# SSD chunks of a hybrid decoder trunk cut into five parts, with the next chunk's front issued between this chunk's tail and attention

## The chip, the cores and the metric

The kernel runs on the 8 cores of one Trainium2 chip. Each core takes two of the sixteen sequences and works alone; the cores exchange nothing. A core has a matmul engine (TensorE, PE), which reads SBUF and writes PSUM, a vector engine (VectorE, DVE), an activation engine (ScalarE, ACT), a third elementwise engine (GpSimd, POOL) and a queue that only starts transfers (SyncE, SP). Every engine works off its own list of instructions in the order in which the program wrote them; semaphores between the lists carry the dependencies. PSUM has eight banks of 512 f32 columns. The metric is device microseconds of the slowest core.

## The reference

Two layers, each with one input projection, three groups of heads and one output projection (cut):

```python
for i in range(DEPTH):
    h = rmsnorm(x, norm_w[i])
    x = x + hybrid_mixer(h, w_in[i], ...)
return rmsnorm(x, final_norm_w)

# hybrid_mixer
proj = h @ w_in
z, xbc, dt, q, k, v, conf = _split(proj, IN_SPLITS)
xbc = silu(causal_depthwise_conv(xbc, conv_w, conv_b))       # 4 taps
y = ssd_chunked(xs, dtp, A, Bs, Cs) + d_skip[:, None] * xs    # chunks of 128 tokens
y_ssd = gated_group_rmsnorm(y, z_ssd, ssd_norm_w, SSD_GROUPS)
y_attn = swa_gqa_sinks(qh, kh, vh, sinks) * silu(z_attn)      # window of 128
c = causal_depthwise_conv(ca * sigmoid(cg), dw_w, dw_b)       # 31 taps
y_conf = silu(layernorm(c, ln_w, ln_b)) * silu(z_conf)
return concatenate([y_ssd, y_attn, y_conf], -1) @ w_out
```

In `ssd_chunked` a chunk needs `L = exp(segment sums of dt*A)`, `M = (C B^T) * L`, the product `M @ xdt` inside the chunk, `C @ state * exp(a_cs)` from the state before it, and then the state is multiplied by the chunk's decay and gets the chunk's own `B^T (xdt * decay)`. So chunk j+1 needs chunk j only through the state.

## The kernel before, in words

A core works through eight supertiles of 512 tokens, four to a sequence, and in each through both layers: 16 passes of `layer_pass`. In a pass the norm, the x/B/C projection with its short convolution, k, v, dt and two thirds of the gates come first. Then come four chunks of 128 tokens, each `ssd_chunk(l, j)` and then `attn_chunk(l, j)`, and at the end LayerNorm statistics and the output projection. A pass that begins a sequence (supertiles 0 and 4, so 4 of the 16 passes) is called a first pass here: its chunk 0 has no state and only half of the attention's key blocks. The other 12 are called regular.

Order: there is no scheduler. `Sched.add` records operations as the Python code calls them, and `emit` gives each engine its own in that order, with a wait wherever an earlier operation of another engine touches the same region. A PSUM region is rounded to whole banks, so one bank's readers and writers wait for each other.

Filler: q, one third of the gates, the GLU and the 31-tap convolution are units of PE work in a queue `fq` (20 units of 8 matmuls, 4 of 31). `fill(budget)` first issues the evacuations of the units in flight (on ACT, or DVE for the GLU product) and then takes units while the budget lasts and one of the banks 0 and 1 is free. A unit's matmuls therefore wait until the evacuation of the bank's last unit is done, wherever that stands in ACT's or DVE's list.

`ssd_chunk` before, for chunk j:
- the front: ten transposes `ps<-identb,xbcT` into banks 7 and 6; ACT copies `xs_tm` and `B_tm`; DVE `xdt`; POOL `xsD` (named `st` in the rows); `C B^T` (`ps<-xbcT`) and the sums (`ps<-ahl,ugo`) into bank 6; DVE `cbTm`; ACT `ea`; `fill(8)`; eight matmuls `ps<-X,ugo` into banks 2 to 5; two ACT exponentials `LT`; POOL `build_X(j+1)` (four `X<-ahl,ugo`); `fill(16)`; DVE `xdd` and `LT<-LT,cbTm`
- the middle: 16 matmuls `ps<-xdt,LT` into banks 6 and 7, the state's `ps<-Sbf,xbcT` into 2 and 3, the new state's `ps<-xdd,B_tm` into 4 and 5; `fill(40)`, which takes two units of 8 or one of 31
- the tail: DVE `ytmp`, `ybuf` (twice), `S<-S,ps`; POOL `S<-S,ea`; ACT `Sbf`; DVE `ybuf<-ybuf,gz`; ACT squares with accumulation (`junk<-ybuf`), Ln and Exp (`gss`); DVE `yssd` (two halves); eight transposes `ps<-identb,yssd` into bank 2; DVE `hy<-ps,pv`

`attn_chunk`: up to eight matmuls of q k^T and mask (`ps<-qT,kT`, `ps<-nmb,identb`) into banks 2 to 5, ACT exponentials `PT`, `fill(8)`, 16 matmuls `ps<-v,PT` into banks 6 and 7, `fill(8)`, DVE `den`, reciprocal, `oa`, `yat`, four transposes `ps<-identb,yat` into bank 2, ACT copy `hy<-ps`.

ACT holds one set of function tables at a time. Exp and Ln, Exp and Tanh, and Silu are in three sets here; a change puts an `ACT_TABLE_LOAD` ahead of the next function. Squares and copies run with any set.

Of the kernel before, what the change touches and what calls it, by code (L numbers as in the profile page):

```python
# [160 lines left out]
class Builder:  # L161
# [478 lines left out]
    def ssd_chunk(self, l, j, first):  # L640
# [9 lines left out]
        for b in range(8):  # L650
            self.tr(psb[:, 7, b * 128:(b + 1) * 128], xbcT[:, b, cs])
        for g in range(2):
            self.tr(psb[:, 6, 512 + g * 128:512 + (g + 1) * 128], xbcT[:, 8 + g, cs])
        self.cp(self.xs_tm, psb[:, 7, :], eng="act")
        dtb = V(dt_j, [[1, 16], [0, 64]])
        self.tt(V(self.xdt, [[64, 16], [1, 64]]), V(self.xs_tm, [[64, 16], [1, 64]]), dtb, ALU.mult)
        self.cp(self.B_tm, psb[:, 6, 512:768], eng="act")
        Db = V(bv[:, 32:33], [[1, 16], [0, 64]])
        self.tt(V(self.xsD, [[64, 16], [1, 64]]), V(self.xs_tm, [[64, 16], [1, 64]]), Db, ALU.mult,
                eng="pool")  # L660
        if STOP == "E1":
            return
        for g in range(2):
            self.mm(ps[:, 6, g * 128:(g + 1) * 128], xbcT[:, 8 + g, cs], xbcT[:, 10 + g, cs])
        Ub = V(self.U_b, [[0, 2], [1, 128]])
        for hl in range(2):
            a_hl = self.ahl[:, hl, j * 16:(j + 1) * 16]
            self.mm(ps[:, 6, 384:400], self.U_b, a_hl, start=(hl == 0), stop=(hl == 1))
        for hl in range(2):
            a_hl = self.ahl[:, hl, j * 16:(j + 1) * 16]  # L670
            self.mm(ps[:, 6, 400:416], self.ones_b, a_hl, start=(hl == 0), stop=(hl == 1))
        self.tt(V(self.cbTm, [[128, 2], [1, 128]]), V(ps[:, 6, 0:1], [[128, 2], [1, 128]]), Ub, ALU.mult)
        self.act(self.ea, ps[:, 6, 384:416], AF.Exp)
        self.fill(8)
        if STOP == "E2":
            return
        for hh in range(2):
            for q in range(2):
                for hl in range(2):
                    self.mm(ps[:, 2 + 2 * hh + q, :], self.G_b, self.X[:, hh, hl, q * 512:(q + 1) * 512],  # L680
                            start=(hl == 0), stop=(hl == 1))
            self.act(self.LT[:, hh * 1024:(hh + 1) * 1024],
                     V(ps[:, 2 + 2 * hh, 0:1], [[1, 1024]]), AF.Exp)
        if j + 1 < NCH:
            self.build_X(j + 1)
        self.fill(16)
        dte = V(self.LT[:, 127:128], [[128, 16], [0, 64]])
        self.tt(V(self.xdd, [[64, 16], [1, 64]]), V(self.xdt, [[64, 16], [1, 64]]), dte, ALU.mult)
        LT4 = V(self.LT, [[1024, 2], [128, 8], [1, 128]])
        cb4 = V(self.cbTm, [[128, 2], [0, 8], [1, 128]])  # L690
        self.tt(LT4, LT4, cb4, ALU.mult)
        if STOP == "E4":
            return
        for hd in range(16):
            self.mm(ps[:, 6 + hd // 8, (hd % 8) * 64:(hd % 8 + 1) * 64],
                    self.LT[:, hd * 128:(hd + 1) * 128], self.xdt[:, hd * 64:(hd + 1) * 64])
        if not first:
            for g in range(2):
                self.mm(ps[:, 2 + g, :], xbcT[:, 10 + g, cs], self.Sbf[:, g * 512:(g + 1) * 512])
        for g in range(2):  # L700
            self.mm(ps[:, 4 + g, :], self.B_tm[:, g * 128:(g + 1) * 128],
                    self.xdd[:, g * 512:(g + 1) * 512])
        self.fill(40)
        ybuf, ytmp = self.ybuf, self.ytmp
        yd = V(ps[:, 6, 0:1], [[1, 1024]])
        if not first:
            eab = V(self.ea[:, 0:1], [[1, 16], [0, 64]])
            self.tt(V(ytmp, [[64, 16], [1, 64]]), V(ps[:, 2, 0:1], [[64, 16], [1, 64]]), eab, ALU.mult)
            self.tt(ybuf, yd, ytmp, ALU.add)
        else:  # L710
            self.cp(ybuf, yd, eng="dve")
        self.tt(ybuf, ybuf, self.xsD, ALU.add)
        snew = V(ps[:, 4, 0:1], [[1, 1024]])
        if not first:
            cdb = V(self.ea[:, 16:17], [[1, 16], [0, 64]])
            S3 = V(Sst, [[64, 16], [1, 64]])
            self.tt(S3, S3, cdb, ALU.mult, eng="pool")
            self.tt(Sst, Sst, snew, ALU.add)
        else:
            self.cp(Sst, snew, eng="dve")  # L720
        self.cp(self.Sbf, Sst, eng="act")
        if STOP == "E6":
            return
# [194 lines left out]
```

How the kernel before makes its waits and increments, by code:

```python
    def emit(self, stack):  # L87
# [27 lines left out]
            eng = engs[en]  # L115
            w = waited[en]
            req = {}
            for d in op["deps"]:
                s, v = sig[d]
                key = id(s)
                if key not in req or req[key][1] < v:
                    req[key] = (s, v)
            for key, (s, v) in req.items():
                if w.get(key, 0) < v:
                    eng.wait_ge(s, v)
                    w[key] = v
            if op["dma"]:
                if en not in dsems:
                    dsems[en] = [newsem("d" + en) for _ in range(self.NDSEM)]
                    dcount[en] = 0
                k = dcount[en]
                dcount[en] = k + 1
                s = dsems[en][k % self.NDSEM]
                need = 16 * (k // self.NDSEM)
                if need > 0 and w.get(id(s), 0) < need:
                    eng.wait_ge(s, need)
                    w[id(s)] = need
                inst = op["fn"](eng)
                inst.then_inc(s, 16)
# [4 lines left out]
                if i in needed:  # L144
                    if en not in cur_sem or cur_cnt[en] >= self.SEM_LIMIT:
                        cur_sem[en] = newsem(en)
                        cur_cnt[en] = 0
                    cur_cnt[en] += 1
                    inst.then_inc(cur_sem[en], 1)
                    sig[i] = (cur_sem[en], cur_cnt[en])
        sp = engs["sp"]
        for key, (s, v) in dma_final.items():
            if waited["sp"].get(key, 0) < v:
                sp.wait_ge(s, v)
```

## Time and profile before

| what | us |
|---|---|
| median of 2 runs (4954.82 to 4959.59) | 4957.2 |
| the profiled execution's own time | 4960.3 |
| its span, slowest core (the others 4929.5 to 4953.9) | 4959.3 |
| PE busy, 65% of the span | 3248.1 |
| DVE busy, 34% | 1685.1 |
| ACT busy, 33% | 1651.0 |
| POOL busy, 18% | 907.9 |

The profiled execution is one run of the program on all cores, and the page shows its slowest core, number 6. A filler unit of eight matmuls of 512 columns takes 1.89 us when the engine's granted clock is at its upper level of 2.4 GHz, and seven of them took 3.10 us at 1.2 GHz, so that the time of a unit tells the level. All 16 passes look alike: their chunk loops differ by tenths of a microsecond, apart from first and regular passes.

### The profile page before, as it was taken

The page shows a single profiled execution, that of the slowest core. Times are in us where ns is not written, and L with a number is a line of the kernel's source. Part 1 is how long each engine was busy: PE and PEld are TensorE (multiplying, and loading weights), DVE is VectorE, ACT ScalarE, POOL GpSimd, SP SyncE. Part 2 cuts the span into 40 slices and gives each one's busy share as a digit, 9 for nine tenths or more (in the row PEclk, how much of TensorE's full clock was granted, in tenths as well). Part 3 has the DMA queues.
Part 4 walks back from the last instruction along what each step waited for, and adds up shares of the span by engine and source line. Part 5 has one row for each costly group of instructions (what it writes and reads, how often), then busy time and mean ns, then how long its engine had stood idle before and what let it go on. Part 6 is the DMA issues. An engine that isn't in the chain of part 4 may idle for free.

```text
span 4959.3 us, 48058 instructions; the slowest of 8 cores (4929.5 to 4959.3 us)
## 1 busy us (share of the span) xinstructions
PE 3248.1 (65%) x16025; PEld 1438.6 (29%) x16328; DVE 1685.1 (34%) x2507; ACT 1651.0 (33%) x2617; POOL 907.9 (18%) x465
## 2 busy tenths in 40 slices
...
GB/s 112 123 131 134 68 102 68 80 74 102 77 78 127 51 89 48 134 79 68 111 68 77 68 102 77 106 106 68 102 60 85 77 94 85 68 136 40 85 63 77
DMA packets 60335, 434.05 MB, mean 88 GB/s; under 512 B 7296, under 2 KB 7296, under 8 KB 15744
## 3 DMA queue, kind: packets, MB, share of 16 engines
...
## 4 chain that ended last, share of the span: by engine, by line
PE 47%; DVE 20%; ACT 11%; issue 8%; another core or an unknown queue 7%; DMA 5%; POOL 2%; DVEq 0%; ACTq 0%; POOLq 0%; SPq 0%
PE ps L272 43%; PE ps L277 3%; ACT junk L292 3%; DVE LT L296 3%; DVE hy L296 2%; DMA ring<-wbf 2%; DVE xdd L296 2%; ACT L292 2%; DVE ybuf L296 2%; POOL X L296 2%; ACT LT L292 2%; DVE cv L296 1%; DMA y<-xo 1%; DVE S L296 1%
## 5 line engine op out<-in xcount | busy, mean ns | idle before, releaser
L272 PE MATMUL ps<-hT,ring 128*128 128x512 bf16 x3600 | 976.3, 420 | 182.6 <-DMA ring<-wbf 143.5
L296 POOL TENSOR_TENSOR X<-ahl,ugo 128x1024 bf16<-128x1024 bf16 x256 | 587.2, 2323 | 1773.4 <-DVE ahl L317 1764.3
L272 PEld LDWEIGHTS ps<-hT,ring 128*128 128x128 bf16 x3712 | 388.7, 106 | 687.5 <-issue 350.4
L272 PE MATMUL ps<-ring,hy 128*128 128x512 bf16 x2016 | 518.4, 419 | 92.4 <-DVE hy L296 87.0
L272 PE MATMUL ps<-ring,hT 128*128 128x512 bf16 (+1 forms) x2012 | 415.3, 363 | 44.4 <-DMA ring<-wbf 38.8
L277 PE MATMUL ps<-identb,hy 128*128 128x128 bf16 x512 | 64.7, 305 | 568.7 <-DVE hy L300 568.7
L272 PE MATMUL ps<-cin,ring 128*128 128x512 bf16 x1922 | 431.3, 379 | 3.6
L292 ACT ACT_TABLE_LOAD x241 | 309.2, 1283 | 251.2 <-PE ps L272 142.0
L296 POOL TENSOR_TENSOR st<-xs_tm,bv 128x1024 f32<-128x1024 bf16 x64 | 165.6, 2588 | 1152.8 <-ACT B_tm L315 1152.8
L272 PEld LDWEIGHTS ps<-ring,hy 128*128 128x128 bf16 x2048 | 215.8, 106 | 387.9 <-issue 202.2
L277 PE MATMUL ps<-identb,yssd 128*128 128x128 bf16 x512 | 60.8, 283 | 333.6 <-DVE yssd L300 333.4
L315 ACT CAST xbcin<-ps 128x512 bf16<-128x512 f32 x192 | 112.9, 588 | 454.8 <-PE ps L272 454.8
L272 PEld LDWEIGHTS ps<-ring,hT 128*128 128x128 bf16 x2048 | 189.8, 102 | 254.7 <-issue 104.3
L296 DVE TENSOR_TENSOR xdd<-xdt,LT 128x1024 bf16<-128x1024 bf16 x64 | 136.5, 2133 | 373.2 <-ACT LT L292 373.2
L272 PEld LDWEIGHTS ps<-cin,ring 128*128 128x128 bf16 x1984 | 190.3, 97 | 229.0
L292 ACT ACTIVATE junk<-xt 128x1024 bf16<-128x1024 f32 x96 | 101.4, 1056 | 401.8 <-DMA xt<-x 296.6
L315 ACT CAST Sbf<-S 128x1024 bf16<-128x1024 f32 x76 | 79.2, 1042 | 455.2 <-DVE S L296 352.5
L277 PEld LDWEIGHTS ps<-identb,hy 128*128 128x128 bf16 x512 | 53.2, 141 | 583.3 <-issue 583.3
L317 DVE COPY xtail<-xbcin 128x3 bf16<-128x3 bf16 x192 | 33.1, 172 | 551.4 <-ACT xbcin L315 551.4
L272 PE MATMUL ps<-qT,kT 64*128 64x512 bf16 x248 | 148.6, 599 | 90.0 <-DVE hy L296 90.0
L272 PE MATMUL ps<-xbcin,ring 128*128 128x512 bf16 x751 | 194.8, 380 | 1.1
L292 ACT ACTIVATE LT<-ps 128x1024 bf16<-128x1024 f32 x128 | 125.8, 1021 | 204.8 <-PE ps L272 204.8
...
## 6 DMA issues: line engine op xcount, KB each, us to landing
...
```

The source lines that it names most:

```text
L272: self.S.add("pe", lambda e: e.matmul(out, lhsT=lhsT, rhs=rhs, start=start, stop=stop), reads=[lhsT, rhs], writes=[out])
L277: self.S.add("pe", lambda e: e.transpose(out, in_, ident), reads=[in_, ident], writes=[out])
L292: self.S.add("act", lambda e: e.activation(out=out, in_=in_, func=func, **kw), reads=rd, writes=wr)
L296: self.S.add(eng, lambda e: e.tensor_tensor(out=out, in0=in0, in1=in1, op=op), reads=[in0, in1], writes=[out])
L315: self.S.add("act", lambda e: e.copy(out, in_), reads=[in_], writes=[out])
L317: self.S.add(eng, lambda e: e.tensor_copy(out, in_), reads=[in_], writes=[out])
```

## The change

`ssd_chunk` gets a fifth argument and is cut into five parts, and `layer_pass` calls the parts of two chunks alternately: the tail of chunk j in two parts, and the front of chunk j+1 in two parts, its PE, ACT and POOL part ahead of the second half of the tail, its four DVE products ahead of attention j. The middle of chunk j+1 stands behind attention j. No operation is added or taken away in the program, no buffer is added, and POOL's list is the same as before.

```diff
         for j in range(NCH):
-            self.ssd_chunk(l, j, first=(seq_start and j == 0))
+            self.ssd_chunk(l, j, fst(j), "tail_a")
+            if j + 1 < NCH:
+                self.ssd_chunk(l, j + 1, fst(j + 1), "front_pe")
+            self.ssd_chunk(l, j, fst(j), "tail_b")
+            if j + 1 < NCH:
+                self.ssd_chunk(l, j + 1, fst(j + 1), "front_dve")
             self.ensure(["q0", "q1", "q2", "q3", "za%d" % j])
-            self.attn_chunk(l, j, first=(seq_start and j == 0))
+            self.attn_chunk(l, j, first=fst(j))
+            if j + 1 < NCH:
+                self.ssd_chunk(l, j + 1, fst(j + 1), "mid")
...
+        if part == "front_pe":
...
+            self.cp(self.xs_tm, psb[:, 7, :], eng="act")
+            self.cp(self.B_tm, psb[:, 6, 512:768], eng="act")
...
+            self.act(self.ea, ps[:, 6, 384:416], AF.Exp)
+            self.fill(8)
...
+                self.act(self.LT[:, hh * 1024:(hh + 1) * 1024],
+                         V(ps[:, 2 + 2 * hh, 0:1], [[1, 1024]]), AF.Exp)
+            if j + 1 < NCH:
+                self.build_X(j + 1)
+            self.fill(16)
+        elif part == "front_dve":
...
+        elif part == "mid":
...
+            self.fill(40)
+        elif part == "tail_a":
...
+            self.cp(self.Sbf, Sst, eng="act")
+        elif part == "tail_b":
+            self.tt(ybuf, ybuf, self.gz[:, j, 0:1024], ALU.mult)
```

Ahead of the loop stand `front_pe`, `front_dve` and `mid` of chunk 0, in the old order. The bodies of the parts are the old lines; only `xdt` and `cbTm` (both on DVE) have moved behind the rest of the front.

PE's list in the first pass, from the transposes of chunk 1's front to those of its tail, before:

```order
L277 MATMUL ps<-identb,xbcT 128x128 x10
L272 MATMUL ps<-xbcT 128x128 x2
L272 MATMUL ps<-ahl,ugo 128x16 x4
L272 MATMUL ps<-hT,ring 128x512 x8
L272 MATMUL ps<-X,ugo 128x512 x8
L272 MATMUL ps<-hT,ring 128x512 x8
L272 MATMUL ps<-ring,hT 128x512 x8
L272 MATMUL ps<-xdt,LT 128x64 x16
L272 MATMUL ps<-Sbf,xbcT 128x512 x2
L272 MATMUL ps<-xdd,B_tm 128x512 x2
L272 MATMUL ps<-hT,ring 128x512 x16
L277 MATMUL ps<-identb,yssd 128x128 x8
```

and now, from the middle of chunk 1 to the transposes of its tail; the ten `xbcT` transposes and what follows are chunk 2's:

```order
L272 MATMUL ps<-xdt,LT 128x64 x16
L272 MATMUL ps<-Sbf,xbcT 128x512 x2
L272 MATMUL ps<-xdd,B_tm 128x512 x2
L272 MATMUL ps<-hT,ring 128x512 x16
L277 MATMUL ps<-identb,xbcT 128x128 x10
L272 MATMUL ps<-xbcT 128x128 x2
L272 MATMUL ps<-ahl,ugo 128x16 x4
L272 MATMUL ps<-hT,ring 128x512 x8
L272 MATMUL ps<-X,ugo 128x512 x8
L272 MATMUL ps<-hT,ring 128x512 x8
L272 MATMUL ps<-ring,hT 128x512 x8
L277 MATMUL ps<-identb,yssd 128x128 x8
```

The next chunk's front, with its three units of filler, now stands between the middle and the `yssd` transposes of this chunk's tail.

ACT's list at the same place, from the state's copy of chunk 1 on (`sig` and `gz` are evacuations of filler), before:

```order
L315 CAST Sbf<-S 128x1024
L292 ACTIVATE junk,gss<-ybuf 128x512 x2
L292 ACTIVATE gss<-gss 128x2 x2
L292 ACTIVATE sig<-ps 128x512
L292 ACTIVATE PT<-ps 128x512 x4
L292 ACTIVATE sig<-ps 128x512
L315 COPY hy<-ps 128x4x128
L315 COPY xs_tm<-ps 128x1024
L315 COPY B_tm<-ps 128x256
L292 ACTIVATE ea<-ps 128x32
L292 ACTIVATE LT<-ps 128x1024 x2
```

and now:

```order
L315 CAST Sbf<-S 128x1024
L315 COPY xs_tm<-ps 128x1024
L315 COPY B_tm<-ps 128x256
L292 ACTIVATE ea<-ps 128x32
L292 ACTIVATE sig<-ps 128x512
L292 ACTIVATE LT<-ps 128x1024 x2
L292 ACTIVATE sig<-ps 128x512
L292 ACTIVATE junk,gss<-ybuf 128x512 x2
L292 ACTIVATE gss<-gss 128x2 x2
L292 ACTIVATE gz<-ps 128x512
L292 ACTIVATE PT<-ps 128x512 x4
```

The tail's squares (`junk,gss<-ybuf`) stood right behind the state's copy `Sbf`; now `xs_tm`, `B_tm`, `ea` and both `LT` of the next chunk and two evacuations stand between them, and `xs_tm` stands behind `Sbf` and no longer behind the attention's copy `hy`.

DVE's list from the end of chunk 1's tail through its attention, before:

```order
L296 TENSOR_TENSOR hy<-ps,pv 128x8x128
L309 SCALAR_TENSOR_TENSOR cin<-sig,ps 128x512
L296 TENSOR_TENSOR den<-ps,bv 128x8
L771 RECIPROCAL den<-den 128x8
L296 TENSOR_TENSOR oa<-ps,den 128x512
L296 TENSOR_TENSOR yat<-oa,gz 128x512
L296 TENSOR_TENSOR xdt<-xs_tm,dts 128x1024
L296 TENSOR_TENSOR cbTm<-ps,ugo 128x256
L309 SCALAR_TENSOR_TENSOR cin<-sig,ps 128x512
L296 TENSOR_TENSOR xdd<-xdt,LT 128x1024
L296 TENSOR_TENSOR LT<-LT,cbTm 128x2048
```

and now:

```order
L296 TENSOR_TENSOR hy<-ps,pv 128x8x128
L296 TENSOR_TENSOR xdt<-xs_tm,dts 128x1024
L296 TENSOR_TENSOR cbTm<-ps,ugo 128x256
L296 TENSOR_TENSOR xdd<-xdt,LT 128x1024
L296 TENSOR_TENSOR LT<-LT,cbTm 128x2048
L309 SCALAR_TENSOR_TENSOR cin<-sig,ps 128x512
L296 TENSOR_TENSOR den<-ps,bv 128x8
L781 RECIPROCAL den<-den 128x8
L296 TENSOR_TENSOR oa<-ps,den 128x512
L296 TENSOR_TENSOR yat<-oa,gz 128x512
```

The four products of the next chunk, which stood behind `yat`, now stand between `hy` and `den`, and the evacuation `cin` of a filler unit stands behind them.

## Rows read from the trace of the kernel before

**Rows 1.** Waits: engine, line, releaser: us in total, times, longest us

```profile
PE ps L277 <- DVE yssd L300: 333.4, 64, 7.0
...
PE ps L272 <- ACT B_tm L315: 125.0, 64, 3.6
```

**Rows 2.** Stretches: us, busy per engine (instructions), granted clock PEclk, DMA

```profile
3381.00:3391.00 10.00, 7.98 (x23) 2.69 (x25) 2.39 (x4) 3.87 (x6) 0.00 (x0) 0.50 0.00 1
3392.00:3399.00 7.00, 4.81 (x37) 2.58 (x37) 3.91 (x7) 2.29 (x5) 2.38 (x1) 1.00 0.01 2
```

**Rows 3.** Timeline of PE: start, us, operation, idle before; regular pass, chunk 1

```profile
3369.70 0.63 PE L272 MATMUL ps<-xdt,LT 128*128 128x64 bf16 x16 [3.18 <-DVE LT L296]
...
3383.82 0.58 PE L272 MATMUL ps<-qT,kT 64*128 64x512 bf16 x1 [1.48 <-DVE hy L296]
...
3388.39 3.10 PE L272 MATMUL ps<-hT,ring 128*128 128x512 bf16 x7 [0.22 <-issue]
3391.33 0.65 PE L272 MATMUL ps<-v,PT 128*128 128x66 bf16 x16
3391.82 1.89 PE L272 MATMUL ps<-hT,ring 128*128 128x512 bf16 x8
3394.36 0.38 PE L277 MATMUL ps<-identb,yat 128*128 128x128 bf16 x4 [0.65 <-DVE yat L296]
```

**Rows 4.** Timeline of ACT, same pass, chunks 1 and 2

```profile
3362.06 1.94 ACT L292 ACTIVATE LT<-ps 128x1024 bf16<-128x1024 f32 x2 [1.41 <-PE ps L272]
3363.89 0.60 ACT L292 ACTIVATE sig<-ps 128x512 f32<-128x512 f32 x1
...
3376.10 1.04 ACT L315 CAST Sbf<-S 128x1024 bf16<-128x1024 f32 x1 [7.60 <-DVE S L296]
3377.18 0.63 ACT L292 ACTIVATE junk<-ybuf 128x512 bf16<-128x512 f32 x1
...
3395.34 1.01 ACT L315 COPY xs_tm<-ps 128x1024 bf16<-128x1024 bf16 x1
3396.25 0.38 ACT L315 COPY B_tm<-ps 128x256 bf16<-128x256 bf16 x1
```

**Rows 5.** Timeline of DVE, same pass, chunks 0 to 3

```profile
3335.44 2.51 DVE L296 TENSOR_TENSOR ybuf<-ybuf,st 128x1024 f32<-128x1024 f32 x1 [0.17 <-DVE ybuf L296]
...
3370.87 1.23 DVE L296 TENSOR_TENSOR ytmp<-ps,ea 128x1024 f32<-128x1024 f32 x1 [0.72 <-PE ps L272]
...
3374.74 1.21 DVE L296 TENSOR_TENSOR S<-S,ps 128x1024 f32<-128x1024 f32 x1
...
3380.69 0.88 DVE L300 TENSOR_SCALAR yssd<-ybuf,gss 128x512 bf16<-128x512 f32 x2 [3.60 <-ACT gss L292]
...
3401.87 2.62 DVE L296 TENSOR_TENSOR xdd<-xdt,LT 128x1024 bf16<-128x1024 bf16 x1 [3.26 <-ACT LT L292]
...
3448.95 1.23 DVE L296 TENSOR_TENSOR xdd<-xdt,LT 128x1024 bf16<-128x1024 bf16 x1 [8.83 <-ACT LT L292]
```

**Rows 6.** Timeline of POOL, same pass, chunk 1

```profile
3361.90 9.41 POOL L296 TENSOR_TENSOR X<-ahl,ugo 128x1024 bf16<-128x1024 bf16 x4 [0.22 <-PE ps L272]
3371.27 1.90 POOL L296 TENSOR_TENSOR S<-S,ea 128x1024 f32<-128x1024 f32 x1
```

**Rows 7.** Timeline of PE: where mid starts; regular pass, chunks 0, 2, 3

```profile
3331.55 0.63 PE L272 MATMUL ps<-xdt,LT 128*128 128x64 bf16 x16 [0.46 <-DVE LT L296]
...
3407.47 0.63 PE L272 MATMUL ps<-xdt,LT 128*128 128x64 bf16 x16 [1.76 <-DVE LT L296]
...
3454.22 0.63 PE L272 MATMUL ps<-xdt,LT 128*128 128x64 bf16 x16
```

**Rows 8.** Timeline of PE: the same in a first pass, chunks 0 and 1

```profile
3033.14 0.63 PE L272 MATMUL ps<-xdt,LT 128*128 128x64 bf16 x16 [1.68 <-DVE LT L296]
...
3065.42 0.63 PE L272 MATMUL ps<-xdt,LT 128*128 128x64 bf16 x16 [3.18 <-DVE LT L296]
```

**Rows 9.** Groups by line: busy us, mean ns; idle before and releasers

```profile
L292 ACT ACT_TABLE_LOAD x241 | 309.2, 1283 | 251.2 <-PE ps L272 142.0 <-DMA bv<-bvec 66.0 <-DVE cbTm L296 23.6
```

More of the change, by code:

```diff
@@ L561, in layer_pass @@
             return
+        fst = lambda j: (seq_start and j == 0)
+        self.ssd_chunk(l, 0, fst(0), "front_pe")
+        self.ssd_chunk(l, 0, fst(0), "front_dve")
+        self.ssd_chunk(l, 0, fst(0), "mid")
         for j in range(NCH):
-            self.ssd_chunk(l, j, first=(seq_start and j == 0))
+            self.ssd_chunk(l, j, fst(j), "tail_a")
[4 more added lines that the diff above has]
+                self.ssd_chunk(l, j + 1, fst(j + 1), "front_dve")
             self.ensure(["q0", "q1", "q2", "q3", "za%d" % j])
-            self.attn_chunk(l, j, first=(seq_start and j == 0))
+            self.attn_chunk(l, j, first=fst(j))
+            if j + 1 < NCH:
+                self.ssd_chunk(l, j + 1, fst(j + 1), "mid")
         while self.fq or self.f_inflight:
@@ L638, in ensure, with ssd_chunk @@
         self.fill(0)
-    def ssd_chunk(self, l, j, first):
+    def ssd_chunk(self, l, j, first, part):
         ps, psb = self.ps, self.psb
```

159 lines of the change are left out of this document (70 added, 89 removed).

## The prediction

> **What bounds the kernel now.** I read the list of waits first, then the timelines of the four engines over one regular pass. Filler and projections keep PE the busiest engine, but the chunk loop is not bound by PE's work: the largest wait inside it is PE's `yssd` transposes for DVE, 333.4 us in 64 chunks, and the `C B^T` matmuls wait another 125.0 us for ACT's `B_tm` copy [rows 1]. Those are links of one chain through PE, DVE and ACT that goes round once in a chunk. I measure it from the start of one middle (the first `xdt,LT` matmul) to the next: 38.15 us from chunk 0 to 1, 37.77 from 1 to 2, 46.75 from 2 to 3, which holds two 31-tap units more, and 32.3 in a first pass [rows 3, 7, 8].
>
> The chain before: middle, `ytmp` 1.17 us later, DVE tail, squares and `gss` on ACT, `yssd`, `hy`, attention, `yat`, transposes, `xs_tm`, `B_tm`, filler, X matmuls, `LT`, `xdd` and `LT` products, middle [rows 3 to 5]. The change splits off the next chunk's front, which needs nothing of this chunk, and lays it beside the tail. That is a gain if the two run in parallel; whether they do, each engine's list decides. I walk through the new lists with durations of these rows, starting with chunk 1, time 0 at its middle.
>
> **Chunk 1 to 2, new order.** The state's matmul writes bank 2, which ACT's copy `hy` of attention has to leave first. That copy ended about when `xs_tm` now starts, 0.98 us behind the `yat` transposes [rows 3, 4]; the middle begins 0.2 us behind these, so with the semaphore the matmul starts at 1.0 instead of 0.5, and `ytmp` at 1.7. From `ytmp` to the end of the state's add is 5.08 us (3370.87 to 3374.74 plus 1.21) [rows 5]: 6.8. PE meanwhile runs its two filler units and the ten transposes, until about 6.1 (1.9, twice 1.73 by the spacing in rows 3, and 0.7), and then waits, because on ACT `xs_tm` now stands behind `Sbf`: 0.15 and 0.95 for `Sbf`, 1.29 for the two copies (3395.34 to 3396.63), 0.14 to PE [rows 4]: `C B^T` starts at 9.35, and PE has stood for about 3.3 us. 0.5 later `ea` may start. Its table is not there, since a Silu gate was evacuated before: a load of 1.283 us [rows 9]. The next filler unit then waits until `sig`, 0.6 [rows 4], has emptied its bank, for two units are in flight behind each middle; X is queued behind it on PE, and ACT's `LT` waits for X. The unit starts at 12.0.
>
> Here the clock counts. From about 6 to 12 PE does only a few small matmuls. In the present loop the clock stands at 0.50, the 1.2 GHz level, over 3381 to 3391, behind such a wait, and at 1.00 over 3392 to 3399 [rows 2]; the unit behind the wait takes 3.10 for seven matmuls, the one after it 1.89 for eight [rows 3]. So I give the unit 3.4 us in place of 1.7, and to the X matmuls behind it, half of which the first `LT` needs, 1.5 (0.9 at the upper level, 1.7 at the lower). `LT` twice and the next evacuation take 2.43 (3362.06 to 3364.49), the squares start 0.1 before its end [rows 4]: 19.35. From the squares to `yssd` 3.5 us (3377.18 to 3380.69), with a load inside, from `yssd` to the attention's first matmul 3.13 (to 3383.82) [rows 3 to 5]: 26.0.
>
> Then POOL. `build_X` runs 9.41 us from the end of the X matmuls (17.75) to about 27.4, and the state's product S for 1.90 behind it [rows 6]. Now `yssd` and the front's products fall into that stretch. `xdd` took 2.62 beside `build_X` and 1.23 without, and the add of `xsD` 2.51 beside S against the 1.2 of its neighbours [rows 5]. No row shows `yssd` beside POOL. Bounds: nothing, or as with `xdd` a bit more than double, 0.9 us; I take 0.9, since `xdd` is the nearest row. The Trainium skill (GPSIMD Engine Reference, Key points) says that POOL shares its SBUF interfaces with DVE and contends with DVE instructions that have two SBUF inputs or run in a 2-port mode. `xdd` agrees with it (2.62 against 1.23); for `yssd`, with one tensor input, it hangs on the mode, which no row here shows.
>
> So attention starts at 26.9. Its eight matmuls take 4.4, but the filler unit behind them waits for `cin`, which on DVE stands behind the four products: from the end of `hy` (26.75) 4.85 us when undisturbed, as the sum of 1.23, 0.42, 1.23, 1.23, 0.68 and the gaps, and 1.0 more for the 2.5 us beside POOL; bounds 0 and 1.3. Unit at 32.8, at the lower clock again 3.2 to the `v,PT` matmuls (2.94 to 3.4 [rows 3]), 3.03 to the `yat` transposes (3391.33 to 3394.36) [rows 3], 0.2 to the middle: 39.25, against 37.77. **Plus 1.5.**
>
> **Chunk 0 to 1.** The head ends at 7.5 instead of 6.8 (the add of `xsD` ends at 3337.95, and 1.21 for the state follows [rows 5, 7]). `ea` needs no load and the first evacuation is a copy, so the filler unit starts at 11.4; but the gate `za0` brings Silu, and `LT` then needs a load. The rest is as above, with 0.6 instead of 1.0 in the products: 39.6 against 38.15. **Plus 1.5.** In a first pass the head is about 1.9 shorter, but so was the old loop, and there the shorter attention no longer helps, for the four products and `cin` take longer than its four matmuls: 37.7 against 32.3, **plus 5.4**.
>
> **Chunk 2 to 3.** Three further loads stand on the chain: gate units are evacuated between `ea` and `LT` and behind `LT`. The unit starts at 13.3, attention at 29.9, no POOL work disturbs. The two 31-tap units come then, 6.7 each by the 0.216 us spacing in rows 3, and 1.6 for the first one's cold start: middle at 50.2 against 46.75. **Plus 3.5.** Before, the `yssd` wait of this chunk was the price; now two waits of some 3.5 stand ahead of the filler unit, and some 1.7 ahead of `yssd`.
>
> From the middle of chunk 3 on, list and work are the old ones. Table loads: I count 19 in a pass where there were 15, so 305 for 241 [rows 9]; those on the chain are in the walk. POOL's list and the transfers' order stay. The weights of the 31-tap units are loaded when the last gate unit has run, and the first of them is needed some 17 us later, so they stay hidden.
>
> **Sum.** A regular pass 1.5 + 1.5 + 3.5 = 6.5, twelve of them 78; a first pass 5.4 + 1.5 + 3.5 = 10.4, four of them 42; together 120 us on the profiled execution's own 4960.3 (span 4959.3): **5080 us**, 2.5% over the median 4957.2. What attention now hides, the `xdd` and `LT` products (5.6 us from `xdd` to the middle in chunk 2 [rows 5, 7]), is paid back by the `Sbf` copy, the load, the evacuation, the cold unit and the later `yssd`.
>
> **Rivals.**
> - *POOL does not slow the moved products.* Then 1.5 and 1.9 us fall away in chunks 0 and 1, 54 us in all: 5026. For it: no row shows `yssd` beside POOL; against it `xdd` and the add of `xsD` [rows 5].
> - *Not slower: the clock does not fall ahead of the front's filler unit.* The `C B^T` matmuls, the sums and the transposes lie in the gap and might keep it up. Price: 1.7 for the unit and 0.6 for X, three times a pass, 110 us: 4970, no change. If it stays up behind attention too, 1.5, 1.5 and 1.6 more: 4896, and without POOL's slowing 4842. It decides if the first unit behind the front takes 1.9 us and not 3.4. Against it: behind the wait for `yssd`, where PE does little for as long, the clock is at 0.50 [rows 2].
> - *Slower still.* X wholly at the lower clock, or the second unit of attention cold as well, 1.5 to 3 us a pass: 5104 to 5128.
> - *Table loads.* The Trainium skill (ScalarE: Activation LUTs, What ACT_TABLE_LOAD costs) puts a change of set at about 2.66 us, 1.28 for the load and 1.38 for a drain. With some seven more loads on the chain in a pass, an estimate by it adds 155 us: 5235. The trace speaks against it: the 3.5 us from the squares to `yssd` hold two squares with their sums, the load, Ln and Exp, and have no room for 1.38 more. I give it no more than 2 in 100.
>
> **How the numbers follow.** The forecast 0.50, from 5040 to 5100 with its own spread (X 0.9 to 1.7, unit 2.9 to 3.4); no slowing by POOL 0.20; the clock up 0.18, of which 0.07 is over 2% faster; later, with the loads' price, 0.12. This kernel's measurement tells 2%, 99 us, from no change, so slower begins at 5056: nearly all of the forecast and all of the later case, 0.57; same 0.36; faster 0.07. The range leaves out the faster end of the clock case and the loads: 4965 to 5125.
>
> **What would show it.** PE's wait for `B_tm` would grow from about 2 us a chunk to over 3 in three chunks of four, a wait of the filler unit for `sig`, `qT` or `gzc` on ACT would be new, and the waits for `yssd` would shrink but not go. The first unit of eight behind the front would take about 3.4 us, `yssd` about 1 us a half beside `build_X`, and there would be 305 table loads. A regular pass would go 39 to 40 us from middle to middle in chunks 0 and 1 and 50 in chunk 2. I am wrong if the middles lie under 36 us apart, that is if the front's chain on ACT ends before the tail's would have.

## The result, and the profile after

The changed kernel is slower by 1.9%: the ratio to the kernel before is 1.0192, with a 95% interval from 1.0164 to 1.0220, which has 2% inside it. In some executions the cores of one die ran at a lower clock; these are left out of the ratios of both kernels. The three runs behind the ratio took 5046.9, 5050.2 and 5072.6 us, where the kernel before took 4954.8 to 4967.2; one more on record, of 5045.2, is not in the ratio. The 5072.6 is the profiled run (span 5071.6, slowest core 5), which answers to the profiled 4960.3 before. It is the longest of them, so its 112 us more overstate the 95 us of the ratio. The forecast was 5080, from 4965 to 5125.

The measure of the prediction was the time from the start of one middle to the next. Means over the twelve regular passes and the four first passes, read from PE's timeline:

| us from middle to middle | chunk 0 to 1 | 1 to 2 | 2 to 3 | first pass, 0 to 1 | chunk 3 to the next pass |
|---|---|---|---|---|---|
| before | 38.3 | 37.9 | 46.6 | 32.1 | 163.4 |
| after, as predicted | 39.6 | 39.25 | 50.2 | 37.7 | unchanged |
| after, measured | 39.8 | 40.4 | 48.1 | 37.3 | 164.4 |

Over all passes the three loops grew by 103.4 us in sum. With 1.0 more in each of 15 stretches from chunk 3 to the next pass, and 4.7 less ahead of the first middle, that makes the 112 us by which the span grew, to within 2.

The waits of after (us in total, times, longest), which answer to [rows 1]:

```profile
DVE yssd L300 <- ACT gss L292: 728.2, 64, 19.2
...
PE ps L272 <- ACT B_tm L315: 221.5, 64, 4.5
...
PE ps L277 <- DVE yssd L300: 194.4, 91, 3.8
...
PE ps L272 <- ACT gzc L292: 59.7, 16, 3.7
...
PE ps L272 <- ACT sig L292: 57.0, 32, 2.3
```

PE waits 139 us less for `yssd` than in [rows 1] and gives 96.5 of it back at `B_tm` and 117 at the banks of the filler unit (`gzc`, `sig`), which is a new wait. Its wait for DVE's `LT` product shrank from 100.6 to 23.7 us. The first row tells where the tail went: DVE, which had waited 191.0 us for `gss` before, now waits 728.2.

PE's timeline over chunk 1 of a regular pass, which answers to [rows 3] (start, us, operation, idle before):

```profile
3735.11 0.63 PE L272 MATMUL ps<-xdt,LT 128*128 128x64 bf16 x16
...
3744.39 0.27 PE L272 MATMUL ps<-xbcT 128*128 128x128 bf16 x2 [3.27 <-ACT B_tm L315]
...
3747.06 3.57 PE L272 MATMUL ps<-hT,ring 128*128 128x512 bf16 x8 [2.31 <-ACT sig L292]
3750.42 2.67 PE L272 MATMUL ps<-X,ugo 128*128 128x512 bf16 x8
...
3759.93 0.58 PE L277 MATMUL ps<-identb,yssd 128*128 128x128 bf16 x4 [3.14 <-DVE yssd L300]
3761.97 0.58 PE L277 MATMUL ps<-identb,yssd 128*128 128x128 bf16 x4 [1.46 <-DVE yssd L300]
3764.03 0.58 PE L272 MATMUL ps<-qT,kT 64*128 64x512 bf16 x1 [1.48 <-DVE hy L296]
...
3768.56 3.57 PE L272 MATMUL ps<-hT,ring 128*128 128x512 bf16 x8 [0.16 <-DVE cin L309]
...
3775.40 0.63 PE L272 MATMUL ps<-xdt,LT 128*128 128x64 bf16 x16
```

ACT's timeline over the same stretch, which answers to [rows 4]:

```profile
3742.02 1.04 ACT L315 CAST Sbf<-S 128x1024 bf16<-128x1024 f32 x1 [4.16 <-DVE S L296]
3742.97 1.01 ACT L315 COPY xs_tm<-ps 128x1024 bf16<-128x1024 bf16 x1
...
3744.94 1.28 ACT L292 ACT_TABLE_LOAD   x1 [0.69 <-PE ps L272]
3746.23 0.20 ACT L292 ACTIVATE ea<-ps 128x32 f32<-128x32 f32 x1
...
3752.33 1.94 ACT L292 ACTIVATE LT<-ps 128x1024 bf16<-128x1024 f32 x2 [5.42 <-PE ps L272]
...
3754.63 0.64 ACT L292 ACTIVATE junk<-ybuf 128x512 bf16<-128x512 f32 x1
```

The chain goes `Sbf`, `xs_tm`, `C B^T`, `ea`'s load, `sig`, the cold filler unit, X, `LT`, and only then the squares, 19.5 us behind the middle; they had stood at 7.5 before (3377.18 less 3369.70 [rows 3, 4]). The tail waits for the next chunk's front.

The granted clock in three stretches of this chunk (us, busy per engine, PEclk): ahead of the filler unit, in it, and in the two units behind X:

```profile
3741.20:3747.00 5.80, 0.36 (x6) 0.29 (x6) 0.67 (x1) 4.20 (x6) 1.90 (x1) 0.84 0.00 0
3747.10:3750.40 3.30, 3.30 (x8) 1.09 (x9) 1.81 (x2) 0.00 (x0) 0.00 (x0) 0.50 0.00 0
3752.93:3756.79 3.86, 3.78 (x17) 1.40 (x15) 0.00 (x0) 3.69 (x8) 3.86 (x3) 1.00 0.00 0
```

PE worked 0.36 of 5.80 us, and the unit behind ran at 1.2 GHz, 3.57 us in place of 1.89.

The groups of the table loads [rows 9] and of `yssd` (count, busy us, mean ns):

```profile
L292 ACT ACT_TABLE_LOAD x305 | 391.3, 1283 | 518.9 <-PE ps L272 282.9 <-DVE cin L309 148.9 <-DMA bv<-bvec 66.3
...
L300 DVE TENSOR_SCALAR yssd<-ybuf,gss 128x512 bf16<-128x512 f32 x128 | 126.5, 1029 | 728.2 <-ACT gss L292 728.2
```

305 loads were predicted. `yssd` had taken 0.48 us a half [rows 5]; why it now takes 1.03 in the mean is seen in single instructions of DVE and POOL in chunk 1:

```profile
3758.16 1.63 DVE L300 TENSOR_SCALAR yssd<-ybuf,gss 128x512 bf16<-128x512 f32 x1 [9.24 <-ACT gss L292]
...
3759.71 2.12 DVE L300 TENSOR_SCALAR yssd<-ybuf,gss 128x512 bf16<-128x512 f32 x1
```

```profile
3757.61 1.89 POOL L296 TENSOR_TENSOR X<-ahl,ugo 128x1024 bf16<-128x1024 bf16 x1
...
3759.46 2.08 POOL L296 TENSOR_TENSOR S<-S,ea 128x1024 f32<-128x1024 f32 x1
```

The first half ends at 3759.79, 0.29 us behind the end of POOL's instruction (3759.50); the second at 3761.83, 0.29 behind the end of the next (3761.54).

### The profile page after: what moved, and what is told of

Its sections match the earlier page's. It is cut to its first block, busy times and chain, and to the rows that moved or that the text cites. A ratio compares the mean times of both kernels' runs of the same rounds, so it can differ in the third digit from the quotient of the medians.

```text
span 5071.6 us, 48217 instructions; the slowest of 8 cores (5018.3 to 5071.6 us)
## 1 busy us (share of the span) xinstructions
PE 3368.0 (66%) x16328; PEld 1466.6 (29%) x16328; DVE 1655.7 (33%) x2507; ACT 1721.3 (34%) x2681; POOL 805.7 (16%) x465
## 4 chain that ended last, share of the span: by engine, by line
PE 46%; DVE 18%; ACT 14%; issue 7%; another core or an unknown queue 7%; DMA 5%; POOL 2%; DVEq 0%; ACTq 0%; POOLq 0%; SPq 0%
PE ps L272 43%; ACT L292 4%; ACT junk L292 3%; PE ps L277 3%; DVE hy L296 2%; DMA ring<-wbf 2%; DVE yssd L300 2%; DVE LT L296 2%; ACT LT L292 2%; POOL X L296 2%; DVE cv L296 1%; DMA y<-xo 1%; DVE xdd L296 1%; DVE S L296 1%
## 5 line engine op out<-in xcount | busy, mean ns | idle before, releaser
L272 PE MATMUL ps<-hT,ring 128*128 128x512 bf16 x3712 | 1048.3, 436 | 236.6 <-DMA ring<-wbf 140.1
L296 POOL TENSOR_TENSOR X<-ahl,ugo 128x1024 bf16<-128x1024 bf16 x256 | 524.1, 2077 | 2150.0 <-DVE ahl L317 1983.7
L272 PE MATMUL ps<-ring,hy 128*128 128x512 bf16 x2048 | 506.1, 408 | 85.8 <-DVE hy L296 84.8
L272 PE MATMUL ps<-ring,hT 128*128 128x512 bf16 (+1 forms) x2048 | 433.8, 371 | 96.6 <-ACT gzc L292 59.7
L272 PE MATMUL ps<-cin,ring 128*128 128x512 bf16 x1984 | 455.2, 388 | 0.0
L300 DVE TENSOR_SCALAR yssd<-ybuf,gss 128x512 bf16<-128x512 f32 x128 | 126.5, 1029 | 728.2 <-ACT gss L292 728.2
L296 POOL TENSOR_TENSOR st<-xs_tm,bv 128x1024 f32<-128x1024 bf16 x64 | 121.6, 1900 | 812.3 <-ACT B_tm L315 724.9
L272 PE MATMUL ps<-X,ugo 128*128 128x512 bf16 x512 | 177.7, 487 | 49.6 <-POOL X L296 49.6
L272 PE MATMUL ps<-xbcin,ring 128*128 128x512 bf16 x768 | 205.7, 392 | 0.2
L272 PE MATMUL ps<-qT,kT 64*128 64x512 bf16 x248 | 137.8, 556 | 88.7 <-DVE hy L296 88.7
```

What stands on the lines that cost most here:

```text
L272: self.S.add("pe", lambda e: e.matmul(out, lhsT=lhsT, rhs=rhs, start=start, stop=stop), reads=[lhsT, rhs], writes=[out])
L296: self.S.add(eng, lambda e: e.tensor_tensor(out=out, in0=in0, in1=in1, op=op), reads=[in0, in1], writes=[out])
L300: self.S.add(eng, lambda e: e.tensor_scalar_mul(out, in0, scalar), reads=[in0, scalar], writes=[out])
```

## The experiments

Each kernel is the changed one with the edit shown, if not said otherwise. A ratio is to the kernel before on the same chip, with its 95% interval; the changed kernel's is 1.0192. The times from middle to middle are means over the passes of the profiled run, as above. For the tail-first kernel they come from its first profiled run, and the ratio from runs timed later.

| kernel | 0 to 1 | 1 to 2 | 2 to 3 | first, 0 to 1 | 3 to next pass | ratio |
|---|---|---|---|---|---|---|
| changed | 39.8 | 40.4 | 48.1 | 37.3 | 164.4 | 1.019 (1.016 to 1.022) |
| no X products | 36.7 | 36.4 | 48.9 | 34.2 | 162.3 | 0.995 (0.993 to 0.997) |
| `yssd` on ACT | 38.4 | 37.2 | 49.8 | 35.9 | 163.0 | 1.009 (1.006 to 1.013) |
| gaps filled | 38.1 | 37.6 | 47.2 | 35.9 | 163.2 | 1.002 (1.001 to 1.004) |
| products late | 43.0 | 44.0 | 48.4 | 36.8 | 162.6 | 1.040 (1.033 to 1.046) |
| `gss` ahead | 38.0 | 39.4 | 48.1 | 36.1 | 164.3 | 1.007 (1.003 to 1.012) |
| `Sbf` late | 33.9 | 38.2 | 47.2 | 33.3 | 164.3 | 0.995 (0.992 to 0.998) |
| and early evacuation | 35.8 | 33.6 | 39.9 | 34.8 | 166.1 | 0.965 (0.962 to 0.969) |
| tail first | 25.3 | 26.7 | 22.9 | 24.3 | 182.7 | 0.911 (0.906 to 0.916) |
| tail first, no early evacuation | 29.2 | 31.2 | 30.8 | 28.5 | 174.0 | 0.932 (0.928 to 0.937) |

**POOL beside `yssd`.**

```diff
-            if j + 1 < NCH:
-                self.build_X(j + 1)
             self.fill(16)
```

> The changed kernel without POOL's X products for chunks 1 to 3 (left out; the X of chunk 0 is used for all chunks). It asks whether POOL is what makes the two yssd halves of chunks 0 and 1 take 2.53 and 3.67 us after the change, against 0.88 in chunk 2, where POOL rests. If POOL does: 0.88 in all chunks, so the middle of chunk 0 to 1 shrinks from 39.9 to about 38.2, that of 1 to 2 from 40.3 to about 37.5, and the kernel by 4.4 us a pass, 70 us. If it was something else in the new place (ACT beside it, the f32 operand), yssd stays at 2.5 to 3.7 and the time within 10 us.

All halves were back at 0.48 us:

```profile
L300 DVE TENSOR_SCALAR yssd<-ybuf,gss 128x512 bf16<-128x512 f32 x128 | 56.5, 483 | 700.0 <-ACT gss L292 700.0
```

The loops of chunks 0 and 1 shrank by 3.2 and 4.0, the kernel by 2.4%, some 120 us, more than `yssd` alone gives (1.65 and 2.79). In chunk 1 the rest is in the front's unit, X and attention's unit, which took 1.3 us less in sum; in chunk 0 these account for 0.4, and the remaining 1.1 I cannot place. The stretch around chunk 3, where chunk 0's front lies, lost 2 us. POOL is the cause of `yssd`'s length. Chunk 2, where POOL rests during `yssd` anyway, became 0.8 longer; that was not expected. It lies in TensorE's matmuls at the lower clock: from its first matmul to `v,PT` the 31-tap unit behind Q K^T took 8.7 us in the mean, where it had taken 7.7 (the granted clock over one of them is 0.75, and 0.90 in the changed kernel). Why the clock rose later there is not shown.

```diff
-                self.tsmul(self.yssd[...], ybuf[...], gss[:, 2 + g:3 + g])
+                self.act(self.yssd[...], ybuf[...], AF.Identity, scale=gss[:, 2 + g:3 + g])
```

> The changed kernel with one operation on another engine: the two yssd halves (ybuf scaled by gss) are computed by ACT instead of DVE, at the same place. Without POOL's X products the halves fell from 2.53 and 3.67 to 0.88 us and the loops by more than that. Theory: it is DVE that POOL holds up, not the operand, so on ACT the halves take about 0.6 us each in all chunks whatever POOL does, and yssd stands behind gss without a semaphore: 1.3 us less in chunk 0, 2.5 in chunk 1, nothing in chunk 2, about 60 us in all. Rival: ACT is held up as well, each half takes over 1 us, and the time stays within 20 us.

On ACT the two halves took 1.33 us in every chunk, with POOL's work as it was. The loops lost 1.4 and 3.2, for the 1.3 and 2.5 expected; chunk 2 became longer again, by 1.7, so the whole came to 1.0%, some 50 us. It is DVE that POOL holds up, not the operand.

**What the cold filler unit costs.**

```diff
+            for _ in range(10 if j else 0):
+                self.mm(ps[:, 4, :], self.ones_b, self.hT[:, 0, :])
             self.cp(self.xs_tm, psb[:, 7, :], eng="act")
...
             self.act(self.ea, ps[:, 6, 384:416], AF.Exp)
+            for _ in range((0, 6, 10, 16)[j]):
+                self.mm(ps[:, 2, :], self.ones_b, self.hT[:, 0, :])
             self.fill(8)
```

> The changed kernel with extra matmuls in the two gaps of the front on PE, 128x512, results overwritten by the X matmuls: 10 ahead of C B^T in chunks 1 to 3 and 6, 10 and 16 behind the sums in chunks 1, 2 and 3; 0.22 us each at the upper clock, about the length of the gaps. It asks what the cold filler unit costs. Theory: PE's clock falls because PE stands; with PE busy the unit takes 1.9 us instead of 3.57 and the X matmuls 1.7 instead of 2.1 to 2.7, 2.2 us in three chunks of a pass, about 100 us less although 62 matmuls a pass are added. Rival: the chain through ACT decides and the clock does not matter, time within 20 us; or the added matmuls run at the lower clock, 0.43 us each, and lengthen the gaps by 2 us each, 100 us or more.

PE in chunk 1, and the clock in the gap and behind it:

```profile
3666.63 1.89 PE L272 MATMUL ps<-hT,ring 128*128 128x512 bf16 x8
3668.35 1.89 PE L272 MATMUL ps<-X,ugo 128*128 128x512 bf16 x8
```

```profile
3660.00:3666.00 6.00, 5.05 (x36) 2.54 (x35) 1.44 (x2) 3.72 (x6) 1.90 (x1) 1.00 0.00 0
3667.00:3672.00 5.00, 4.97 (x24) 2.06 (x21) 1.48 (x2) 2.53 (x4) 2.69 (x2) 1.00 0.01 3
```

The unit starts 11.96 us behind its middle, exactly where it did (11.95), and takes 1.89 in place of 3.57, X 1.89 in place of 2.67. With 62 added matmuls in a pass the kernel is 1.7% faster, 84 us. So the clock rival of the prediction had its price about right (110 us for the three units and X) and its condition wrong: the `C B^T` matmuls, sums and transposes alone did not keep the clock up here.

**What the moved products gain.**

```diff
-            if j + 1 < NCH:
-                self.ssd_chunk(l, j + 1, fst(j + 1), "front_dve")
             self.ensure(["q0", "q1", "q2", "q3", "za%d" % j])
             self.attn_chunk(l, j, first=fst(j))
             if j + 1 < NCH:
+                self.ssd_chunk(l, j + 1, fst(j + 1), "front_dve")
                 self.ssd_chunk(l, j + 1, fst(j + 1), "mid")
```

> One part of the change taken back: DVE's four products of the next front (xdt, cbTm, xdd and the LT product) stand behind attention again, everything else is as changed. Theory: ahead of attention they cost nothing but 0.16 us, and behind it they stand between yat and the middle, 4.85 us less the 0.4 of the yat transposes and start: about 4.3 us in three chunks of a pass, 200 us more than the changed kernel, 5250. Rival: attention's filler unit waits for cin behind these products, so that taking them away starts attention earlier by as much, within 30 us of the changed kernel.

In this kernel `cbTm` reads bank 6 when attention has already written there, so the values of C B^T are lost; the work is the same. The middle now waits for the products:

```profile
3816.14 0.84 PE L272 MATMUL ps<-xdt,LT 128*128 128x64 bf16 x16 [3.55 <-DVE LT L296]
```

The loops grew by 3.1 and 3.6 us in chunks 0 and 1, the kernel by 100 us in all, half of the expected. In chunk 2 and in a first pass's chunk 0 nothing: in chunk 2 a 31-tap unit of 6.87 us ahead of the middle covers the products wherever they stand. So the place ahead of attention does hide the products, but that is worth 100 us, not 200.

**Two lines on ACT.** `Sbf` behind `gss`:

```diff
-            self.cp(self.Sbf, Sst, eng="act")
         elif part == "tail_b":
...
                 self.tsmul(self.yssd[...], ybuf[...], gss[:, 2 + g:3 + g])
+            self.cp(self.Sbf, Sst, eng="act")
```

> The changed kernel with one line moved: ACT's Sbf copy stands behind the tail's gss instead of ahead of xs_tm. Theory: with Sbf ahead, xs_tm waits for the state's add and then for the copy, 1.9 us after the transposes have ended; with it gone C B^T starts that much earlier in chunks 1 and 2 (PE's wait for B_tm 1.5 to 2 us instead of 3.3 to 4.5), the whole chain behind it too: 1.8 us in three chunks of a pass, 86 us. Rival: the wait goes elsewhere (the filler unit waits for its evacuation anyway, or Sbf delays PT by its 0.95 us): less than 20 us.

120 us where 86 were expected. The 1.8 us expected in each of three chunks came out as 5.9, 2.2 and 0.9. In chunk 1 `C B^T` waits 1.47 in place of 3.27, as the theory says. In chunk 2 attention started 2.2 us earlier, but the 31-tap unit behind Q K^T took 8.5 us for 7.7. Chunk 0 lost 5.9. Rows of PE, DVE and POOL there:

```profile
3603.66 0.27 PE L272 MATMUL ps<-xbcT 128*128 128x128 bf16 x2 [1.52 <-ACT B_tm L315]
...
3605.09 2.69 PE L272 MATMUL ps<-hT,ring 128*128 128x512 bf16 x8 [1.08 <-ACT qT L315]
```

```profile
3616.69 0.88 DVE L300 TENSOR_SCALAR yssd<-ybuf,gss 128x512 bf16<-128x512 f32 x2 [10.20 <-ACT gss L292]
```

```profile
3617.66 1.90 POOL L296 TENSOR_TENSOR S<-S,ea 128x1024 f32<-128x1024 f32 x1 [1.00 <-ACT Sbf L315]
```

`C B^T` waited 4.55 there before this edit, so 3.0 of the 5.9 are the copy; 0.9 is a less cold unit; and 1.65 is `yssd`, 0.88 for 2.53, by an effect I had not seen: POOL's S must not overwrite what `Sbf` reads, so it now waits for that copy, and `yssd`, which runs while ACT copies, meets no POOL instruction.

Then the evacuations of the two units in flight right behind the tail's DVE work:

```diff
             self.ssd_chunk(l, j, fst(j), "tail_a")
+            self.fill(0)
```

> The kernel with Sbf behind gss, and one more line moved: the evacuations of the two filler units in flight are issued right behind the tail's DVE work, ahead of xs_tm on ACT, where ACT waits for the transposes, and no longer behind ea. Theory: the front's filler unit waits 1.1, 2.3 and 3.7 us behind the sums for its bank because gate and sig evacuations with their table loads stand behind ea; now it starts right behind the sums, or behind ea's own load only, and LT and the tail come earlier by 1, 2 and 3 us in chunks 0 to 2: some 80 us below the kernel with Sbf moved. Rival: DVE's cin evacuation and ACT's loads now delay the tail or xs_tm by as much: within 20 us of it.

Another 147 us, where 80 were expected. In chunk 2 the unit had waited 3.7 for `gzc` and taken 3.5; now it stands right behind the sums and is warm:

```profile
3581.88 0.25 PE L272 MATMUL ps<-ahl,ugo 128*128 128x16 bf16 x4
3581.99 1.89 PE L272 MATMUL ps<-ring,hT 128*128 128x512 bf16 x8
```

I had counted the wait and not the clock that falls behind it. 32 table loads went too (305 to 273), since a gate evacuated early no longer stands between two functions of another set. Chunk 0 lost 1.9 of what it had gained: there `yssd` meets POOL's X products again and takes 3.7 us for two halves.

**The order of the lists.** ACT's and DVE's part of the tail ahead of `ea`, filler and `LT`, all else as changed:

```diff
             if j + 1 < NCH:
                 self.ssd_chunk(l, j + 1, fst(j + 1), "front_pe")     # to the sums
+            self.ssd_chunk(l, j, fst(j), "tail_gss")
+            if j + 1 < NCH:
+                self.ssd_chunk(l, j + 1, fst(j + 1), "front_x")      # ea, fill, X, LT
             self.ssd_chunk(l, j, fst(j), "tail_b")
```

> The changed kernel with ACT's and DVE's part of the tail (gate product, squares, gss, yssd) issued ahead of ea, the filler unit and LT; PE's list, Sbf, the evacuations and the banks stay as changed. Theory: yssd is then ready 13 us behind the middle instead of 23 and beside no X product, but PE reaches its transposes only behind the filler unit, X and two units, which start later by gss and its load, so attention moves from 28 to 26 only: 1 to 2.5 us less in three chunks, 50 to 120 us, 4925 to 5000. The lists of all engines have to be turned, ACT's alone buys little. Rival: ACT's list is the whole matter, and the loop falls to below 34 us a chunk, 4750 or less.

1.2%, 60 us, at the lower end of the expected: chunks 0 and 1 lost 1.8 and 0.9 us, chunk 2 nothing, for most of the wait only moves. In chunk 1 PE's filler unit waits 4.99 for `sig`, and attention's 4.28 for `cin`, because `cin` stands behind the four products on DVE, and two of these meet `build_X` and S now (2.21 and 2.58 us for 1.22):

```profile
3439.17 3.51 PE L272 MATMUL ps<-hT,ring 128*128 128x512 bf16 x8 [4.99 <-ACT sig L292]
...
3456.91 3.17 PE L272 MATMUL ps<-hT,ring 128*128 128x512 bf16 x8 [4.28 <-DVE cin L309]
```

All of it together, with the tail ahead on every engine (cut to the calls; one filler unit less stands ahead of the transposes):

```diff
             self.ssd_chunk(l, j, fst(j), "tail_a")         # gate product ahead of S's add, no Sbf
+            self.fill(0)
+                self.ssd_chunk(l, j + 1, ..., "front_t")   # transposes to sums, xdt, cbTm
+            self.ssd_chunk(l, j, fst(j), "tail_gss")       # squares, gss, yssd
+                self.ssd_chunk(l, j + 1, ..., "front_x")   # ea, fill(8), X, LT, build_X, fill(8)
+            self.ssd_chunk(l, j, fst(j), "tail_tr")        # transposes into bank 7, hy
+                self.ssd_chunk(l, j + 1, ..., "front_dve2")
+            self.cp(self.Sbf, self.Sst[l], eng="act")
```

> Both moves, and the tail ahead of the front on the engines that the chain uses: the gate product stands ahead of the state's add on DVE, squares, gss and yssd stand ahead of ea, the filler unit and LT, xdt and cbTm ahead of yssd, the yssd transposes go to bank 7 and not 2, and one filler unit instead of two stands between X and these transposes. Theory: what made the change slow is the order on ACT, the front's work queued ahead of the tail's. Then yssd comes about 11 us after the middle and not 23, the attention at 15 to 17 and not 28, PE waits little, and a chunk takes 24 to 29 us instead of 40 in chunks 0 and 1; 25 to 40 us a pass, 400 to 640 us, 4400 to 4650. Rival: PE's own work and the cold clock bound the loop, since filler is only moved to the end of the pass: no more than 100 us below the kernel with Sbf moved.

> The tail-first kernel once more, for an interval, since one of its four runs alone was undisturbed (4523.7 us). Theory: the loop times of 25, 26 and 23 us do not depend on the run, so 4500 to 4550 us and a ratio to before of 0.905 to 0.915. Rival: that run was lucky and the usual one lies near 4600, a ratio of 0.92 to 0.93.

4515 to 4524 us in six runs that count and 4579 in a seventh, 8.9% below the kernel before (interval 8.4 to 9.4%). PE in chunk 2 of a regular pass:

```profile
3116.96 0.63 PE L272 MATMUL ps<-xdt,LT 128*128 128x64 bf16 x16
...
3124.48 0.27 PE L272 MATMUL ps<-xbcT 128*128 128x128 bf16 x2 [1.50 <-ACT B_tm L315]
...
3124.70 1.89 PE L272 MATMUL ps<-hT,ring 128*128 128x512 bf16 x8
...
3129.87 0.61 PE L277 MATMUL ps<-identb,yssd 128*128 128x128 bf16 x8
3130.41 0.39 PE L272 MATMUL ps<-qT,kT 64*128 64x512 bf16 x1
...
3139.67 0.63 PE L272 MATMUL ps<-xdt,LT 128*128 128x64 bf16 x16
```

The `yssd` transposes stand 12.9 us behind the middle, and PE does not wait for `yssd` here; attention starts at 13.5, where it had started at 29.9 in chunk 2 of the changed kernel. In chunks 0 and 1 it starts at 15.7 and 16.7, in the mean of the regular passes, where it had started at 28.4 and 28.9. The loops lost 846 us in sum over the 16 passes, but the rest of the passes took 18.3 us more each, 293 in 16: the filler that a faster loop doesn't use runs at the end of the pass, three 31-tap units more in each.

The same with `yssd` on ACT:

```diff
-                self.tsmul(self.yssd[...], ybuf[...], gss[:, 2 + g:3 + g])
+                self.act(self.yssd[...], ybuf[...], AF.Identity, scale=gss[:, 2 + g:3 + g])
```

> The same with yssd on ACT. Theory: yssd stands ahead of build_X in time now, so that POOL no longer slows it and only a semaphore is saved, while ACT gets 1.2 us more ahead of LT: within 30 us of the kernel with yssd on DVE. Rival: build_X still meets yssd, and this one is faster by 2 us a chunk, 60 to 100 us.

4518.6 us in its profiled run, the one that counts: no difference, but not for the reason that the theory gives. POOL does still hold up `yssd` in the tail-first kernel on DVE, in 49 of its 128 halves:

```profile
L300 DVE TENSOR_SCALAR yssd<-ybuf,gss 128x512 bf16<-128x512 f32 x128 | 118.3, 965 | 229.9 <-ACT gss L292 228.6
```

With `yssd` on ACT the loops of chunks 0 and 1 became 0.6 and 2.3 us shorter, as the rival says for chunk 1, and that of chunk 2 1.7 longer; the two nearly cancel. And without the early evacuation:

> The tail-first kernel without the early evacuation: the two units in flight are evacuated behind ea again. Theory: the front's filler unit then waits for gss, ea and an evacuation with its load, some 5 us more than now in chunks 1 and 2 and 3 in chunk 0, and is cold; X, LT and the yssd transposes come later by 3 to 5 us, as the transposes have no slack: 150 to 300 us above the tail-first kernel. Rival: the time that PE waits there is hidden because attention waits for DVE's products anyway: within 50 us of it.

The loops grew by 4 to 8 us, as expected, 259 us over the passes; 139 came back behind chunk 3 (174.0 for 182.7 us), so the kernel lost only some 110 us (0.9323 for 0.9109), less than the 150 expected at least.

Is the interleaving needed for that, or does the better tail do it? The kernel before with the two lines of its tail moved:

```diff
+        self.tt(ybuf, ybuf, self.gz[:, j, 0:1024], ALU.mult)
         snew = V(ps[:, 4, 0:1], [[1, 1024]])
...
-        self.cp(self.Sbf, Sst, eng="act")
...
             self.tsmul(self.yssd[...], ybuf[...], gss[:, 2 + g:3 + g])
+        self.cp(self.Sbf, Sst, eng="act")
```

> The kernel before, without any interleaving, with two lines of the tail moved: the gate product ahead of the state's add on DVE, and ACT's Sbf copy behind gss. It asks what the better tail is worth without the change. Theory: the squares started when the gate product and Sbf had ended, 6.3 us behind ytmp; now 5.2, so 1.1 us less in each of 64 chunks, 70 us: 4890. So most of the gain of the tail-first kernel (440 us below before) comes from the interleaving with the lists in the right order, not from the tail alone. Rival: the tail's order is what counts, and this kernel comes within 100 us of the tail-first one, below 4650.

On cores 4 to 7 its profiled run took 4873.3 to 4892.4 us, where these cores of the kernel before took 4937.7 to 4959.3: some 60 us less, near the 70 expected. The shortest of its six runs took 4901.6, where the kernel before took 4960.7 at least on the same chip. So these two moves alone do not do it. The early evacuation, bank 7 and the shorter filler were not tried in the old order, so what they would be worth without the interleaving stays open.

## Why the prediction was right, and where it was off

The walk through chunk 1, us behind its middle at 3735.11:

| step | predicted | measured |
|---|---|---|
| `C B^T` | 9.35 | 9.28 |
| filler unit | 12.0 | 11.95 |
| squares | 19.35 | 19.52 |
| `yssd` | 22.85 | 23.05 |
| attention | 26.9 | 28.92 |
| its filler unit | 32.8 | 33.45 |
| next middle | 39.25 | 40.29 |

- **Head, load, evacuation, cold unit: right**, each to 0.2 us. The unit took 3.36 (3747.06 to 3750.42) for the 3.4 given; the `sig`, `gzc` and `qT` waits are there, and so are the 305 loads at 1.283. The function behind a load starts 0.01 us after it (3744.94 plus 1.28, `ea` at 3746.23), so the rival of the dearer loads falls. The X matmuls took 1.9 us to the first `LT`, for the 1.5 given.
- **`yssd` beside POOL: mis-sized.** I took 0.9 us from `xdd`'s "a bit more than double" as a factor. It is no factor. All 49 halves that took more than 0.6 us end 0.28 or 0.29 us behind the end of a POOL product, and none of the short ones lies inside one: DVE waits until POOL's instruction ends, up to 1.8 us a time and twice in chunk 1. The price was 1.65 and 2.79. The row of `xdd` [rows 5] could be read in that way too, 2.62 being 1.23 and the rest of one POOL instruction. The Trainium skill (SBUF — State Buffer, Who interferes with whom) calls the port pair of the two an exclusive lock; these rows agree, by the 0.28 to 0.29 us. With a wait for POOL's whole instruction, 1.86 to 1.90 us for each half, the bound of my term would have been some 3.8 us and not 0.9, and both prices lie inside it.
- **Front products beside POOL: predicted 0.6 and 1.0, measured nothing.** With DVE idle beside it `build_X` took 7.45 us and not the 9.41 of [rows 6], and was done before `hy`. From Q K^T to the filler unit 4.5 us passed for the 5.9 predicted. The two errors in chunks 0 and 1 partly cancelled, which is luck: plus 1.6 and 2.5 for the 1.5 and 1.5 forecast.
- **Chunk 2: too dear by 2.** Up to attention the walk holds (29.9 predicted, 29.88 measured). Then I had put all of Q K^T at the lower clock and 1.6 on the 31-tap unit:

```profile
3803.13 0.67 PE L277 MATMUL ps<-identb,yssd 128*128 128x128 bf16 x8 [1.80 <-DVE yssd L300]
3805.28 0.37 PE L272 MATMUL ps<-qT,kT 64*128 64x512 bf16 x1 [1.48 <-DVE hy L296]
...
3808.53 7.61 PE L272 MATMUL ps<-cin,ring 128*128 128x512 bf16 x31
...
3823.39 0.63 PE L272 MATMUL ps<-xdt,LT 128*128 128x64 bf16 x16
```

A 31-tap unit runs until 1.8 us ahead of the `yssd` transposes here. Q K^T then starts at the upper clock, half of it at 0.32 us a matmul, and takes 3.25 for 4.4; the unit behind takes 7.61 for 8.3. The granted clock (the 0.94 and the 0.50) in the two halves of Q K^T:

```profile
3805.28:3806.80 1.52, 1.52 (x5) 0.43 (x5) 1.52 (x3) 0.69 (x2) 0.00 (x0) 0.94 1.00 420
3806.80:3808.50 1.70, 1.70 (x4) 0.34 (x4) 1.60 (x2) 0.97 (x2) 0.00 (x0) 0.50 0.80 333
```

- **First passes: right**, plus 5.2 for 5.4 in the first loop. The 1.0 us more from chunk 3 to the next pass, in all passes, was not predicted, and I have not found its cause.
- **Sign and size.** The regular pass came to plus 5.5 for the 6.5 predicted, the first pass to 9.3 for 10.4, so 103 for 120 in the loops of the profiled run. That 5080 lies so near to its 5072.6 is in part luck, as it was the longest of the runs. Over the runs of the ratio it is 1.9%, with 1.6 to 2.2 in the interval, so that slower by more than 2%, to which I gave 0.57, and within 2%, which had 0.36, are both left open. The mechanism holds. The sum was off by 17 us: chunk 2 was 33 too dear over the 16 passes, and chunk 1, where the two errors did not quite cancel, 16 too cheap.

What made the change slow is not that the front lies beside the tail: the tail-first kernel keeps the interleaving and is 8.9% faster than the kernel before. Of the 10.8% between the two, the `Sbf` copy behind `gss` gave 2.4 and the early evacuation 3.0, both with the front still ahead of the tail. The last 5.4 came with the tail ahead on all engines, the gate product, bank 7 and one filler unit less ahead of the transposes; these were not taken apart. The tail ahead on ACT and DVE alone gave 1.2.
